# First taps of the up stages' early tiles on ScalarE, with a new order of weight splitting

## The diff under test

In the tiles named in `TAPS_BY_ACT`, ScalarE makes the first tap with bias (`scale * x + bias`), as soon as VectorE has scaled the tile; VectorE waits for it in place of its own instruction. The eleventh weight tile's low part moves from tile 7 to tile 8, and the 12th to 14th by one tile each. ScalarE's high parts are spread anew over the pairs: in each pair the first named comes before the gelu, the rest after the gelu and the odd tile's first tap.

```diff
-LO_AHEAD = {1: 6, 2: 7, 3: 8, 4: 9, 6: 10, 7: 11, 8: 12, 9: 13, 10: 14}
-HI_AHEAD = {1: (7, 8), 2: (9, 10), 3: (11, 12), 4: (13,), 5: (14,)}
+LO_AHEAD = {1: 6, 2: 7, 3: 8, 4: 9, 6: 10, 8: 11, 9: 12, 10: 13, 11: 14}
+HI_AHEAD = {1: (7, 8), 2: (9,), 3: (10,), 4: (11, 12), 5: (13, 14)}
+TAPS_BY_ACT = {"up1": (3, 4, 6, 8, 9, 10, 11), "up2": (1, 2, 3, 4, 6, 8, 9, 10, 11)}
+TAP0 = {"up1": 0, "up2": len(TAPS_BY_ACT["up1"])}
...
-            def ffn_gelus(up):
+            def ffn_gelus(up, off, w, b):
                 unrolled = len(PAIRS_OF[up]) // 4
+
+                def first_tap(n):
+                    if n in TAPS_BY_ACT[up]:
+                        m, s = n // 2, n % 2
+                        act.wait_ge(tile_read, T0[up] + n + 1)
+                        act.activation(work[:, 2 * s, 0:SEQ], stage[:, s, off + 1:off + 1 + SEQ], ACT.Identity,
+                                       scale=vec(w, m + s * KFF + 2 * KFF), bias=vec(b, m + s * KFF)) \
+                           .then_inc(tap_ready, 1)
 
                 def up_body(it):
                     for s in range(4):
                         if not isinstance(it, int):
                             w_to_hi(up, it, s + 3)
-                        elif s % 2:
-                            for n in HI_AHEAD.get(it * 2 + s // 2, ()):
+                        elif s % 2 == 0:
+                            first_tap(4 * it + s)
+                        else:
+                            for n in HI_AHEAD.get(it * 2 + s // 2, ())[:1]:
                                 w_to_hi(up, 0, n)
                         if s % 2:
                             act.wait_ge(a_ready, it * 2 + (s // 2 + 1 + KFF * (up == "up2")))
                             act.activation(work[:, 1, 0:SEQ], work[:, 0, 0:SEQ], ACT.Gelu_apprx_tanh) \
                                .then_inc(gelu_ready, 1)
+                            if isinstance(it, int):
+                                first_tap(4 * it + s)
+                                for n in HI_AHEAD.get(it * 2 + s // 2, ())[1:]:
+                                    w_to_hi(up, 0, n)
...
-                            step(dve.tensor_scalar(row, stage[:, s, off + 1:off + 1 + SEQ],
-                                                   vec(w, m + (s * KFF + 2 * KFF)), vec(b, m + s * KFF),
-                                                   ALU.mult, ALU.add))
-                            after_step()
+                            if isinstance(it, int) and it_n + n in TAPS_BY_ACT[up]:
+                                dve.wait_ge(tap_ready, TAP0[up] + TAPS_BY_ACT[up].index(it_n + n) + 1)
+                            else:
+                                step(dve.tensor_scalar(row, stage[:, s, off + 1:off + 1 + SEQ],
+                                                       vec(w, m + (s * KFF + 2 * KFF)), vec(b, m + s * KFF),
+                                                       ALU.mult, ALU.add))
+                                after_step()
```

More of the change, by code:

```diff
@@ L354, in two_block_kernel @@
         gelu_ready = sem("gelu_ready")
+        tap_ready = sem("tap_ready")
         taps_done = sem("taps_done")
@@ L1268, in _ @@
                           lambda k: xh[:, k, CUT:L1])
-            ffn_gelus("up1")
+            ffn_gelus("up1", N_META - CUT - 1, "conv_w_ffn", "conv_b_ffn")
             down_removed("down1", "post1f", "g_ffn_post")
@@ L1414, in _ @@
                           lambda k: xh2[:, k, :])
-            ffn_gelus("up2")
+            ffn_gelus("up2", 0, "ffn_conv_w_2", "ffn_conv_b_2")
             rows_rooted("down2")
```

## The computation

```python
h2 = rmsnorm(h_res, g_ffn_pre[l])                                    # block 1
up = centred_dwconv(h2 @ w_up[l], conv_w_ffn[l], conv_b_ffn[l])      # 3 taps: y = b + x[-1]*w0 + x[0]*w1 + x[+1]*w2
a, v = jnp.split(up, 2, axis=-1)
ffn_out = (jax.nn.gelu(a) * v) @ w_down[l]
...
u = h @ w_up[layer].astype(h.dtype)                                  # block 2
u = causal_depthwise_conv(u, ffn_conv_w[layer], ffn_conv_b[layer])   # 3 taps, causal
u_gate, u_val = jnp.split(u, 2, axis=-1)
f = jax.nn.gelu(u_gate, approximate=True) * u_val
y = f @ w_down[layer].astype(f.dtype)
```

## The kernel as it stood

| | before |
|---|---|
| median of 3 runs | 1582.26 us (1581.83 to 1583.42) |
| profiled execution | 1582.33 us, span 1580.5 us, TensorE clock 1.0 of full |
| TensorE busy | 1570.8 us (99%) |
| VectorE busy | 1103.5 us (70%); 9.65 of 10 us from 1270 to 1280 us |
| ScalarE busy | 557.0 us (35%); 1.70 of 10 us from 1270 to 1280 us |
| first tap on VectorE (L1605) | 88 times, 543 ns |
| gelu on ScalarE, 128x512 (L1144) | 44 times, 631 ns |
| DMA of a weight tile, issue to landing | 3.5 us median |

### Its profile

One profiled execution on the slowest core, in us unless ns is written; L12 is line 12 of the kernel. 1 busy time (PEld: TensorE's weight loads), 2 busy tenths in 40 slices (PEclk: granted clock), 3 DMA queues, 4 the chain that ended last, 5 costly groups with the idle time before them and its releaser, 6 DMA issues.

```text
span 1580.5 us, 24351 instructions
## 1 busy us (share of the span) xinstructions
PE 1570.8 (99%) x9542; PEld 1417.9 (90%) x9542; DVE 1103.5 (70%) x1594; ACT 557.0 (35%) x809; POOL 47.3 (3%) x93
## 2 busy tenths in 40 slices
PE   9999999999999999999999999999999999999998
PEld 9999999999999988998889898888889888888887
DVE  6334456689888853278999898974656899988224
ACT  5123333542222222254234444458335422222112
POOL 1110000000000000000001010000000000040000
PEclk9999999999999999999999999999999999999999
DMA  5443222233333233333333232322332333363332
GB/s 175 115 137 93 87 70 86 79 95 93 93 93 88 87 105 107 94 103 92 101 99 87 80 101 74 94 82 80 96 102 70 107 94 98 101 159 93 102 98 93
DMA packets 44793, 154.18 MB, mean 98 GB/s; under 512 B 6346, under 2 KB 6374, under 8 KB 44720
## 3 DMA queue, kind: packets, MB, share of 16 engines
q1 hardware_dynamic: 41472, 146.21, 30.5%
q0 software_dynamic: 3248, 6.93, 2.0%
HBM read 148.88 MB, written 4.51 MB: 97 GB/s over the span
## 4 chain that ended last, share of the span: by engine, by line
PE 89%; DVE 8%; ACT 1%; DMA 1%; issue 1%; SPq 0%; DVEq 0%
PE ps L539 65%; PE ps L741 8%; PE ps L549 7%; PE ps L914 4%; DVE wlo L1444 2%; PE ps L577 1%; DVE work L1845 1%; DVE work L1570 1%; DVE work L1573 1%; PE ps L965 1%; DMA raw<-w_dram 1%; DVE work L1605 1%; DVE stage L1561 1%; PE ps L854 1%; DVE fl L1619 0%
## 5 line engine op out<-in xcount | busy, mean ns | idle before, releaser
L539 PE MATMUL ps<-xh,whi 128*128 128x258 f32 (+2 forms) x1800 | 495.2, 326 | 1.1 <-DVE stage L1566 0.8
L539 PE MATMUL ps<-xh,wlo 128*128 128x258 f32 (+2 forms) x1800 | 490.6, 323 | 0.0
L539 PE MATMUL ps<-xl,whi 128*128 128x258 f32 (+2 forms) x1800 | 489.9, 323 | 0.0
L1018 ACT ACTIVATE whi<-raw 128x1024 fp32r<-128x1024 f32 x270 | 285.3, 1058 | 476.4 <-DMA raw<-w_dram 454.7
L1444 DVE TENSOR_TENSOR wlo<-raw,whi 128x1024 fp32r<-128x1024 f32 x270 | 329.1, 1219 | 171.7 <-ACT whi L1018 171.1
L539 PEld LDWEIGHTS ps<-xh,whi 128*128 128x128 f32 x1800 | 301.5, 189 | 29.0 <-issue 3.4
L539 PEld LDWEIGHTS ps<-xh,wlo 128*128 128x128 f32 x1800 | 300.7, 189 | 27.1
L539 PEld LDWEIGHTS ps<-xl,whi 128*128 128x128 f32 x1800 | 301.4, 189 | 25.7 <-issue 0.2
L1845 DVE SCALAR_TENSOR_TENSOR work<-cin,vecs,work 128x512 f32<-128x512 f32 x240 | 180.1, 751 | 6.9
L1566 DVE TENSOR_TENSOR stage<-ps,rstd 128x516 f32<-128x516 f32 x57 | 39.5, 694 | 64.5 <-PE ps L539 62.2
L1573 DVE SCALAR_TENSOR_TENSOR work<-stage,vecs,work 128x512 f32<-128x512 f32 x88 | 66.2, 752 | 7.5 <-DVE work L1570 0.5
(11 more groups left out here) (255 smaller groups left out, 2292.4 us busy)
## 6 DMA issues: line engine op xcount, KB each, us to landing
raw<-w_dram SPq DMA_DIRECT2D x270, 512.0 KB, 3.5
bias_copies_dram<-bias_rows_dram POOLq DMA_DIRECT2D x12, 192.0 KB, 3.8
res<-x_dram SPq DMA_DIRECT2D x8, 264.0 KB, 6.2
res_rows<-turned POOLq DMA_DIRECT2D x32, 64.0 KB, 3.3
out_dram<-gained SPq DMA_DIRECT2D x8, 256.0 KB, 2.0
dftp<-dftp_dram POOLq DMA_DIRECT2D x1, 550.7 KB, 4.5
bias<-bias_copies_dram POOLq DMA_DIRECT2D x4, 128.0 KB, 2.8
bias<-bias_copies_dram POOLq DMA_DIRECT2D x8, 64.0 KB, 3.1
```

The source lines that it names most:

```text
L539: last = pe.matmul(ps[:, bank, 0:b - a], w[:, slot, cols], xx[:, k, a:b], start=start and n == 0, stop=stop and n == 2)
L1018: act.activation(whi[:, slot, :], raw[:, slot, :], ACT.Copy).then_inc(w_hi, 1)
```

## Timing with the edit

The edit cost 1.2% of the run time.

| | before | changed |
|---|---|---|
| median of 5 runs | 1582.4 us (1581.83 to 1583.99) | 1601.02 us (1600.17 to 1601.57) |
| ratio | | 1.0117, 95% interval 1.0105 to 1.0128 |
| span of the profiled execution | 1580.5 us | 1599.1 us |
| TensorE busy | 1570.8 us | 1575.3 us |
| VectorE busy | 1103.5 us | 1096.3 us |

What follows compares the result with a forecast made beforehand. The prediction took TensorE to bound both up stages, with VectorE nearly full and its time per tile until the low part deciding. Up1's 5.8 and up2's 9 us made +14.8 us: 1597 us, range 1589 to 1604.

Steps and rivals of the forecast that it cites:

- That the direction was slower: Whole kernel: slower, 1597 us, with chance 0.93; within 0.2% 0.04, faster 0.03.
- Up2, predicted +9: Up2: TensorE's waits for low parts of 4.0, 4.1 and 1.2 us, sum 9.3, less 0.3 of before.
- the term of the tap: Changed tiles: ScalarE's tap 0.55 us (0.63 overlapped) ahead of the high part; a tile takes 4.9 instead of 3.77 us.
- the forecast of +14.8: Both up stages: up1 5.8 us and up2 9 us lost together, nothing downstream giving it back.
- Up1, predicted +5.8: Up1: TensorE's waits of 0.6 (bank), 1.35, 3.95 and 0.7 us, less 0.8 of before.
- a fourth wait of 0.7: Up1: the last of four TensorE waits summed for this stage, 0.7 us.
- The other side: Up stages: detour hides behind misplaced slack, VectorE gains 0.58 us a tile, 1581.2 us; within 0.2% 0.04, faster 0.03.
- the eleventh, 4.1 us: Up2: eleventh low part, moved from tile 7 to tile 8, ends at 1283.7 against 1279.5: wait 4.1 us.

## Looking back

### Why the prediction was right, and where it was short

**The cause: the high part behind a wait.** The changed kernel takes 1601.0 us against 1582.4. TensorE needs each weight tile as a high part, which ScalarE makes, and a low part, which VectorE cuts with the high part in hand. ScalarE takes its instructions in order, and the change put the making of the high part behind a first tap that cannot begin before VectorE has scaled the current tile; VectorE needs that same high part right after the scaling. So VectorE stood idle 1.83 us in each of 15 tiles of the two up stages (up1 and up2). It paces these tiles; TensorE, which had waited 1.1 us in both stages, waited 14.1. With the high part put ahead of the tap, and all else as changed, the kernel took 1580.7 us and TensorE waited nowhere in these stages: without the wrong order there is no loss. With the taps given back to VectorE and only their waits left on ScalarE, the kernel took 1601.2 us. In its profiled execution 16.3 us of the loss lay in these stages; another 3.7 us came from a slow start of the kernel, ahead of all that was edited. So taps on ScalarE are not needed for most of the loss.

**That the direction was slower: right.** The prediction wrote down, tile by tile, what ScalarE has to do between the scaling and the low part, and saw that VectorE, 9.65 of 10 us busy in this stretch, has no slack for it. TensorE was 99% busy and waited only 1.1 us in these stages, so no more was to be won there, and nothing downstream pays a loss back. All but 0.45 us of the loss is in the traces between VectorE's first scaling of up1 and the end of up2's changed tiles. That first scaling is 0.45 us late (335.35 against 334.90), that of up2 7.92 us (1248.55 against 1240.63). TensorE's tile 13 of up2 starts at 1305.08, so its tile 15 at about 1316.0 (two tiles of 5.45 us) against 1297.4, 18.6 us late, which is the whole difference of the spans.

**Up2, predicted +9, measured 10.7.** The waits of TensorE for low parts that were forecast were 4.0, 4.1 and 1.2 us at tiles 10, 11 and 13; measured were 4.24, 2.00 and 1.19, and 0.34 at tile 9. (A tile's start is some 0.2 to 0.3 us later than the wait says, because the profile counts a wait from the modelled end of the last matmul; tile 10 began 4.5 us later by its wait.) The 2.00 is the same delay in another guise: after the wait of 4.24 us tile 10 ran part of its matmuls at the lower clock and took 8.0 us instead of 5.45, so it was only ready for the eleventh low part later. VectorE, which in these tiles waited for ScalarE alone, had the eleventh low part done at 1292.63 us whatever TensorE's clock was, so this clock loss cost nothing on top. What did cost was the term of the tap.

**The mis-sized term: the tap.** The prediction took ScalarE's first tap to last 0.63 us like the gelu. It takes 0.82 us, and the high part starts 0.72 and not 0.55 us after its start. A tile grew to 5.11 us and not 4.92; up to the low part that releases TensorE last that is seven tiles in up2 (1.3 us) and four in up1 (0.8 us), by this estimate 2.1 of the 3.8 us by which the forecast of +14.8 fell short. The gelu reads neither scale nor bias from memory; the tap reads both. Other groups of ScalarE in the kernel before show the step, with no such operand, and with one (columns: busy us, mean ns):

```profile
L1144 ACT ACTIVATE work<-work 128x512 f32<-128x512 f32 x44 | 27.8, 631 | 103.4 <-DVE work L1573 103.2
...
L1331 ACT ACTIVATE cin<-cin,vecs 128x512 f32<-128x512 f32 x8 | 5.4, 717 | 0.0
```

And the tap with two, in the changed kernel's up2:

```profile
L1142 ACT ACTIVATE work<-stage,vecs 128x512 f32<-128x512 f32 x9 | 7.3, 816 | 25.1 <-DVE stage L1578 25.1
```

The Trainium skill, "ScalarE: Activation LUTs", section "What ACT_TABLE_LOAD costs", says that each operand read per partition adds about 93 ns to an activation. These rows agree, with 86 and 99 ns.

**Up1, predicted +5.8, measured 7.5.** TensorE's waits of 1.18 us for a bank and of 1.18 and 3.95 us for low parts 10 and 11 stand against forecasts of 0.6, 1.35 and 3.95. By the start of tile 11 TensorE is 6.0 us later than before, beyond the 0.45 us of the beginning. Then comes the second short term, the clock: it was granted 1.00 before the 3.95 us wait, and 0.69 from 378 to 382 and 0.88 from 382 to 386 us after it. That costs 1.5 us where the forecast had a fourth wait of 0.7. The prediction had no term for the clock at all. The 0.45 us ahead of the first changed tile arose in the kernel's first 15 us and is not of the change. Tap 2.1, clock 0.8 and these 0.45 make some 3.3 of the 3.8 us; what the rest is was not found.

**The other side, 1581.2 us if ScalarE's part hides behind slack.** It needs the high part to be ready ahead of the scaling. The code did not have it so, but with that one thing repaired the kernel took 1580.7 us, so the price given to that case was right. The gain was 1.7 us with an interval of 0.3 to 3.3 us, which holds the 1.1 us that the prediction named as all that could be won.

**The later low parts.** The change also cuts low parts 11 to 14 one tile later. The prediction counted that as one of the terms (the eleventh, 4.1 us). Alone, in the kernel before, it cost 3.9 us (1586.3 us); with VectorE's taps gone and the high parts early it cost nothing. What share of the 18.6 us it has in the changed kernel no run shows, since the changed order was not run with the old table. (As the code stands the two cannot go together: VectorE would want the eleventh high part in tile 7, and ScalarE makes it behind tile 8's tap.) An estimate from the changed kernel's rows: cut in tile 7, which begins at 370.35 us in up1 and 1284.02 in up2, and with its high part in time, the eleventh low part would be done 1.8 us later, ahead of the 375.1 and 1290.7 us at which TensorE wanted it. Its waits of 3.95 and 2.00 us would go. What tiles further on would then wait for is left out of this estimate; so some 6 of the 18.6 us, about a third, seem to need the later low parts as well as the wrong order.

### What to carry to other kernels

When work moves to an engine that has idle time, look at what stands behind it in that engine's order: an instruction that waits for the current tile holds back everything prefetched after it, and a busy share of 17 to 35% says nothing of that. Put what is needed first and depends on nothing recent ahead of what waits, and move the consumer's schedule to shorter lead only once the time that pays for it is really there.

### What the runs showed of the hardware

TensorE had been busy without a pause from 1272.74 to 1278.47 us and then waited 4.24 us. After that the granted clock went from 1.00 to 0.58 and 0.57 of full in two stretches of 4 us (the changed kernel's profile in stretches, up2); that is the lower level, 1.2 GHz, mixed with some of the higher, 2.4 GHz:

```profile
1276.00:1280.00 4.00, 2.47 (x11) 1.70 (x10) 3.36 (x6) 0.36 (x1) 0.00 (x0) 1.00 0.16 17
1280.00:1284.00 4.00, 1.29 (x3) 1.11 (x4) 2.54 (x3) 1.40 (x2) 0.00 (x0) 0.58 0.30 116
1284.00:1288.00 4.00, 4.00 (x12) 3.11 (x11) 3.75 (x7) 0.63 (x1) 0.00 (x0) 0.57 0.01 4
1288.00:1292.00 4.00, 2.68 (x12) 1.88 (x10) 2.10 (x4) 1.76 (x2) 0.00 (x0) 1.00 0.17 13
```

The matmuls show it directly, by the distance of their starts, 0.43 us at the lower level and 0.23 us at the higher:

```profile
1285.86 0.63 PE L542 MATMUL ps<-xl,whi 128*128 128x512 f32 x1
1286.29 0.63 PE L542 MATMUL ps<-xh,wlo 128*128 128x512 f32 x1
...
1288.46 0.39 PE L542 MATMUL ps<-xh,whi 128*128 128x512 f32 x1
1288.69 0.40 PE L542 MATMUL ps<-xl,whi 128*128 128x512 f32 x1
```

The Trainium skill, "TensorE: Matmul & The Clock Gate", section "Wait — 56ns, not 53.3ns?", gives 426.7 and 215.7 ns from start to start for 512 columns. The first agrees; the second is 0.23 us here. A single wait of 2.7 us, in the kernel with the later low parts alone, was already followed by a clock of 0.86 over 10 us and cost 1.8 us of longer matmuls, two thirds as much again as the wait. The waits of 0.8 us in the kernel before and of 1.18 and 2.00 us in the changed kernel were followed by no such fall: the clock stayed 1.00. Nor does the clock fall only behind a change that makes TensorE wait: in the run that kept the waits and left ScalarE's taps out it was 0.69 and 0.50 in the two stretches from 8 to 16 us, at the start of the kernel, where the kernel before had 1.00, and that execution was 3.7 us late from there on.
